# Layer 1's middle query and key projections by one level of Strassen's scheme, and decode value rows in four column groups

**Profiler page.** The page is one execution under the profiler, slowest core; times in us unless marked ns, Lnnn a source line. Parts: engine busy times, 40 slices in busy tenths (PEclk is TensorE's granted clock), DMA queues, the critical chain, the costliest instruction groups (busy, mean ns, idle before and its releaser), DMA issues. The chain is left out here.

```text
span 3587.4 us, 44774 instructions
## 1 busy us (share of the span) xinstructions
PE 3361.9 (94%) x18040; PEld 2472.6 (69%) x18040; DVE 1667.4 (46%) x3907; ACT 631.4 (18%) x1640; POOL 94.6 (3%) x138
## 2 busy tenths in 40 slices
PE   8999999766989999999999999999997999999997
PEld 5675566554557777776787767766754777777686
DVE  0315555687254333357770213223546343335777
ACT  1214322233120000000030211112323000000002
POOL 0000000011000000000000000001210000000000
PEclk9999999899999999999999999999998999999998
DMA  3120001397321111111221111212300111101122
GB/s 136 35 59 1 2 14 65 146 349 300 135 77 48 47 41 41 47 54 68 84 77 59 61 61 52 84 48 83 114 19 24 59 35 47 47 35 62 65 89 103
DMA packets 63529, 266.55 MB, mean 74 GB/s; under 512 B 6288, under 2 KB 24728, under 8 KB 52352
## 3 DMA queue, kind: packets, MB, share of 16 engines
q1 hardware_dynamic: 55072, 176.94, 14.3%
q0 software_dynamic: 8288, 87.30, 6.5%
HBM read 246.29 MB, written 17.93 MB: 74 GB/s over the span
## 5 line engine op out<-in xcount | busy, mean ns | idle before, releaser
L512 PE MATMUL ps<-arena 128*128 128x344 f32 (+1 forms) x4928 | 1082.8, 383 | 22.5 <-ACT arena L560 12.0
L512 PEld LDWEIGHTS ps<-arena 128*128 128x128 f32 x4928 | 832.1, 191 | 273.8 <-issue 25.5
L766 PE MATMUL ps<-arena 128*128 128x344 f32 (+1 forms) x2464 | 539.5, 381 | 1.5 <-DVE arena L685 1.5
L766 PEld LDWEIGHTS ps<-arena 128*128 128x128 f32 x2464 | 414.6, 190 | 127.2 <-DVE arena L685 3.4
L2041 PE MATMUL ps<-arena 128*128 128x344 f32 x1152 | 352.7, 463 | 15.0 <-ACT arena L352 5.7
L2041 PEld LDWEIGHTS ps<-arena 128*128 128x128 f32 x1152 | 219.8, 194 | 133.6 <-issue 22.0
L216 PE MATMUL ps<-arena 128*128 128x344 f32 x672 | 199.0, 459 | 9.5 <-DMA arena<-in_w_a 9.5
L2052 PE MATMUL ps<-arena 128*128 128x256 f32 (+1 forms) x864 | 206.4, 395 | 0.0
L2052 PEld LDWEIGHTS ps<-arena 128*128 128x128 f32 (+1 forms) x864 | 178.7, 263 | 24.4 <-issue 6.5
L562 ACT ACTIVATE arena<-arena 128x688 f32<-128x688 f32 (+1 forms) x88 | 55.7, 633 | 757.2 <-DVE arena L624 757.2
L216 PEld LDWEIGHTS ps<-arena 128*128 128x128 f32 x672 | 129.6, 193 | 78.1 <-DMA arena<-in_w_a 9.5
(11 more groups left out here) (327 smaller groups left out, 3569.0 us busy)
## 6 DMA issues: line engine op xcount, KB each, us to landing
arena<-in_w_fi SPq DMA_DIRECT2D x44, 1024.0 KB, 4.8
arena<-in_w_fo SPq DMA_DIRECT2D x16, 1536.0 KB, 6.3
arena<-in_w_fo SPq DMA_DIRECT2D x16, 1280.0 KB, 5.6
arena<-in_w_out_a SPq DMA_DIRECT2D x24, 512.0 KB, 3.5
arena<-in_w_qk SPq DMA_DIRECT2D x24, 512.0 KB, 3.5
arena<-in_c SPq DMA_DIRECT2D x6, 2048.0 KB, 11.5
arena<-in_x SPq DMA_DIRECT2D x6, 1376.0 KB, 10.6
arena<-in_w_a SPq DMA_DIRECT2D x14, 512.0 KB, 3.4
```

Of the source, the lines that this page charges most:

```text
L512: mm = pe.matmul(ps[:, BANK[p], 0:HALF[s]], prod[j][p][0], prod[j][p][1], start=(j == 0), stop=(j == 3))
L766: mm = pe.matmul(ps[:, BANK[p], 0:HALF[s]], prod[p][0], prod[p][1], start=(j == 0), stop=(j == NKP - 1))
```

**Old kernel.**

- median of three runs: 3597.78 us
- profiled execution, its own time: 3589.17 us
- its span: 3587.4 us
- mean granted TensorE clock: 0.973 of full speed
- TensorE matmul busy: 3361.9 us, 94% of the span
- VectorE busy: 1667.4 us, 46%
- ScalarE busy: 631.4 us, 18%
- busy in 1968 to 2450 us, 482 us of half groups 1 to 4: TensorE, VectorE, ScalarE: 465.7, 113.2, 86.0 us

**Computes.**

```python
def odd_mixer(x, bufs, w_in, w_out):
    qkv = (x @ w_in).reshape(b_sz, l_len, 3, DIL_GROUPS, DIL_HPG, DIL_HD)
    for g, (window, dil) in enumerate(DIL_PAIRS):
        q, k, v = qkv[:, :, 0, g], qkv[:, :, 1, g], qkv[:, :, 2, g]
        if bufs is None:
            o, lse = dilated_band_attention(q, k, v, window, dil, slopes[g])
        else:
            o, lse = dilated_gather_attention(q, k, v, bufs[g], window, dil, slopes[g])
        ...
```

**Modification.** Half groups 1 to 4 (`SPLIT`) no longer compute 12 tiles of eight matmuls. Two tiles of a kind (a pair: the two query tiles or the two key tiles) and one chunk of 344 tokens, split into halves of 172, form one unit of seven products of four matmuls of 172 columns. A unit is two dense steps: part 0 has p1, p2, p6 and part 1 has p7, p5, p3, p4. The products take turns on banks 6 and 7. ScalarE copies p1 to SBUF; VectorE adds the others up and writes the results into the packed tiles. Before a chunk, VectorE makes four combinations of its tokens (128 x 688 each), and before a pair four of its weights (128 x 512 each), at fixed steps of the list (`dve_split_ahead`). A split half group loads its weights in three transfers of 1 MB where there were four of 512 KB and one of 1 MB. The decode value rows, in both layers, send their eight matmuls to four column groups of TensorE, with 8 output rows in each, and VectorE adds the four parts up; ScalarE copied them in layer 1 before.

```diff
+        def pe_decode_rows(pe, bank, sl, w):
+
+            for kk in range(KD // 4):
+                for j in range(4):
+                    mm = pe.matmul(ps[32 * j:32 * j + DEC, bank, 0:256], X[:, 4 * kk + j, sl], w[:, 4 * kk + j, :],
+                                   start=(kk == 0), stop=(kk == KD // 4 - 1))
+            return mm
+
+        def dve_decode_rows(dve, bank, dst):
+
+            link("dve", dve, dve.tensor_copy(dst, ps[0:DEC, bank, 0:256]))
+            for j in range(1, 4):
+                ins = dve.tensor_tensor(dst, dst, ps[32 * j:32 * j + DEC, bank, 0:256], ALU.add)
+                if j < 3:
+                    link("dve", dve, ins)
+            return ins
...
+        SPLIT = (1, 2, 3, 4)
+        NY = 6 * len(SPLIT)
...
+        TCD = at(o - 1024 - 12 * OW, 4, 4 * SQ).rearrange("p c (k t) -> p c k t", k=4)
+        WCD = [at(A_L + 2048 * q, 4, 4 * P).rearrange("p c (k n) -> p c k n", k=4) for q in range(2)]
...
+        PARTS = (("p1", "p2", "p6"), ("p7", "p5", "p3", "p4"))
...
+        def product_slot(y, p):
+
+            n = 7 * y + PLACE[p]
+            return ps[:, 6 + n % 2, 0:SQ]
+
+        def slot_free(pe, y, p):
+
+            n = 7 * y + PLACE[p] - 2
+            if n >= 7 * (y - y % 6):
+                z, q = n // 7, D_ORDER[n % 7]
+                if q == "p1":
+                    pe.wait_ge(st_g, G_AT + z + 1)
+                else:
+                    pe.wait_ge(st_e, E_AT + 7 * z + D_FREES[q])
...
+        def pe_split(pe, i, d):
...
+            for p in PARTS[part]:
+                slot_free(pe, y, p)
+                if p in SUM_W:
+                    pe.wait_ge(st_w, W_AT + 4 * (2 * (i - 1) + pr) + SUM_W[p])
+                if p in SUM_T:
+                    pe.wait_ge(st_t, T_AT + 4 * (NCH * (i - 1) + c) + SUM_T[p])
+                for j in range(4):
+                    mm = pe.matmul(product_slot(y, p), prod[j][p][0], prod[j][p][1], start=(j == 0), stop=(j == 3))
+                mm.then_inc(st_m, 1)
+
+        def act_split(act, i, d):
+
+            y = pair_chunk(i, d)
+            act.wait_ge(st_m, M_AT + 7 * y + 1)
+            if y:
+                act.wait_ge(st_e, E_AT + 7 * (y - 1) + 2)
+            act.copy(D_P, product_slot(y, "p1")).then_inc(st_g, 1)
+
+        def dve_split(dve, i, d):
...
+            if part == 0:
+                dve.wait_ge(st_m, m + 2)
+                dve.wait_ge(st_g, G_AT + y + 1)
+                placed(0, t1, D_P, "p2")
+                dve.wait_ge(st_m, m + 3)
+                dve.wait_ge(st_e, e)
+                dve.tensor_tensor(D_U, D_P, out["p6"], ALU.add).then_inc(st_e, 1)
+                return
+            dve.wait_ge(st_m, m + 4)
+            dve.wait_ge(st_e, e + 2)
+            dve.tensor_tensor(D_V, D_U, out["p7"], ALU.add).then_inc(st_e, 1)
+            dve.wait_ge(st_m, m + 5)
+            dve.tensor_tensor(D_X, D_U, out["p5"], ALU.add).then_inc(st_e, 1)
+            dve.wait_ge(st_e, e + 3)
+            placed(1, t2, D_V, "p5")
+            dve.wait_ge(st_m, m + 6)
+            dve.wait_ge(st_e, e + 4)
+            placed(0, t2, D_X, "p3")
+            dve.wait_ge(st_m, m + 7)
+            placed(1, t1, D_V, "p4")
+
+        def dve_split_tokens(dve, i, c):
...
+            dve.tensor_tensor(TCD[:, CT1], b12, b11, ALU.subtract).then_inc(st_t, 1)
+            dve.wait_ge(st_t, t + 1)
+            dve.tensor_tensor(TCD[:, CT2], b22, TCD[:, CT1], ALU.subtract).then_inc(st_t, 1)
+            dve.tensor_tensor(TCD[:, CT3], b22, b12, ALU.subtract).then_inc(st_t, 1)
+            dve.wait_ge(st_t, t + 2)
+            dve.tensor_tensor(TCD[:, CT4], b21, TCD[:, CT2], ALU.subtract).then_inc(st_t, 1)
...
+        def dve_split_ahead(dve, i, d):
+
+            if i + 1 in SPLIT and d == TILES + 6:
+                dve_split_weights(dve, i + 1, 0)
+            if i + 1 in SPLIT and d == (TILES - 1 if i in SPLIT else TILES + 7):
+                dve_split_tokens(dve, i + 1, 0)
+            if i in SPLIT and d == 0:
+                dve_split_weights(dve, i, 1)
+            if i in SPLIT and d in (3, 7):
+                dve_split_tokens(dve, i, d // 4 + 1)
+
         def pe_dense(pe, i, d):
+            if split_step(i, d):
+                return pe_split(pe, i, d)
...
-                for k in range(KD):
-                    mm = pe.matmul(ps[0:P if tt < NT else DEC, b, 0:256], X[:, k, block_slice(g, tt)], w[:, k, :],
-                                   start=(k == 0), stop=(k == KD - 1))
+                if tt == NT:
+                    mm = pe_decode_rows(pe, b, block_slice(g, tt), w)
+                else:
+                    for k in range(KD):
+                        mm = pe.matmul(ps[:, b, 0:256], X[:, k, block_slice(g, tt)], w[:, k, :],
+                                       start=(k == 0), stop=(k == KD - 1))
```

More of the change, by code:

```diff
@@ L261, in pe_rows @@
                         pe.wait_ge(tok_free, rb + n - 1)
-                    for k in range(KD):
-                        mm = pe.matmul(ps[0:m, 6 + n % 2, 0:256], X[:, k, sl], w[:, k, :],
-                                       start=(k == 0), stop=(k == KD - 1))
+                    if tt == NT:
+                        mm = pe_decode_rows(pe, 6 + n % 2, sl, w)
+                    else:
+                        for k in range(KD):
+                            mm = pe.matmul(ps[0:m, 6 + n % 2, 0:256], X[:, k, sl], w[:, k, :],
+                                           start=(k == 0), stop=(k == KD - 1))
                     mm.then_inc(tok_ready, 1)
@@ L272, in dve_rows @@
                 dve.wait_ge(tok_ready, rb + n + 1)
-                dve.tensor_copy(dst[0:m, tt, half * 256:half * 256 + 256],
-                                ps[0:m, 6 + n % 2, 0:256]).then_inc(tok_free, 1)
+                if tt == NT:
+                    dve_decode_rows(dve, 6 + n % 2, dst[0:DEC, tt, half * 256:half * 256 + 256]).then_inc(tok_free, 1)
+                else:
+                    dve.tensor_copy(dst[0:m, tt, half * 256:half * 256 + 256],
+                                    ps[0:m, 6 + n % 2, 0:256]).then_inc(tok_free, 1)
         ROWS = 2 * (NT + 1)
@@ L428, in build @@
         NQ = 2 * KF
-        M_IN = [l * 7 * (NQ + 8) for l in range(2)]
+        SPLIT = (1, 2, 3, 4)
+        NY = 6 * len(SPLIT)
+        M_AT, E_AT, W_AT, T_AT, G_AT = 7 * (NQ + 8), 7 * NQ + 88, 4 * KF + 32 * NKP, 16 * NKP + 12, 2 * NQ + 8
+        M_IN = [l * (M_AT + 7 * NY) for l in range(2)]
         M_OUT = [m + 7 * NQ for m in M_IN]
-        E_IN = [l * (7 * NQ + 11 * 8) for l in range(2)]
+        E_IN = [l * (E_AT + 7 * NY) for l in range(2)]
         E_OUT = [e + 7 * NQ for e in E_IN]
-        W_IN = [l * (4 * KF + 4 * NKP * 8) for l in range(2)]
+        W_IN = [l * (W_AT + 4 * 2 * len(SPLIT)) for l in range(2)]
         W_OUT = [w + 4 * KF for w in W_IN]
-        T_IN = [l * (8 + 4 * NKP * 4 + 4) for l in range(2)]
+        T_IN = [l * (T_AT + 4 * NCH * len(SPLIT)) for l in range(2)]
         T_OUT = [t + 8 for t in T_IN]
-        G_IN = [l * (2 * NQ + 8) for l in range(2)]
+        G_IN = [l * (G_AT + NY) for l in range(2)]
         G_OUT = [g + 2 * NQ for g in G_IN]
@@ L1830, in build @@
         OR = [at(o + q * 3 * OW, 3, OW) for q in range(4)]; o += 12 * OW
-        OE = at(o, 2, 512); o += 1024
+        OE = at(o, 2, 512)
+        SQ = C // 2
+        D_P, D_U, D_X, D_V = (at(o + q * SQ, SQ) for q in range(4)); o += 1024
         assert o <= A_END, o
+        TCD = at(o - 1024 - 12 * OW, 4, 4 * SQ).rearrange("p c (k t) -> p c k t", k=4)
+        assert 16 * SQ <= 12 * OW
+        WCD = [at(A_L + 2048 * q, 4, 4 * P).rearrange("p c (k n) -> p c k n", k=4) for q in range(2)]
         QS, VS = at(A_CONST + 2 * P, 3, 512), at(A_CONST + 2 * P + 1536, 3, 512)
@@ L1863, in packed_block, with packed_views @@
             return slice(blk * P, (blk + 1) * P)
[L1865 to L1877, removed]
+        def packed_views(i, p, t0, n):
             g = HALVES[i][0]
@@ L1881, in packed_copies, with packed_part @@
             if d == 1:
-                return copy(QK[i % 2][:, p, chunk(c)], ps[:, b, 0:C])
+                return [(QK[i % 2][:, p, t0:t0 + n], 0, n, 1)]
             dst = QK[i % 2][:, p, 0:SEQ].rearrange("p (n r i) -> p n r i", r=d, i=P)
[L1884 to L1887, removed]
+            t, end, out = t0, min(t0 + n, SEQ), []
+            while t < end:
+                nb, x = divmod(t, P * d)
+                i0, r = divmod(x, d)
+                left = min(end, (nb + 1) * P * d) - t
+                nr = min(d - r, left) if r or left < d else d
+                ni = left // d if nr == d else 1
+                out.append((dst[:, nb, r:r + nr, i0:i0 + ni], t - t0, ni * nr, nr))
+                t += ni * nr
+            if t0 + n > SEQ:
+                out.append((QK[i % 2][:, p, SEQ:t0 + n], SEQ - t0, t0 + n - SEQ, 1))
+            return out
+        def packed_part(x, first, n, r):
+            x = x[:, first:first + n]
```

(159 more changed lines are left out.)

**Effect.** Change in run time: +0.52%.

The kernel became slower: 3613.68 us against 3593.16 us, both medians of nine runs (the 3597.78 us of before were three of these nine), a ratio of 1.0052 with a 95% interval of 1.0040 to 1.0063. The profiled execution took 3611.08 us, its span 3609.2 us (before: 3587.4 us). TensorE's matmuls were busy 3339.2 us instead of 3361.9 us, VectorE 1791.4 us instead of 1667.4 us.

What follows compares the result with a forecast made beforehand. TensorE was taken to bound the stretch where the change acts. The terms -23 - 15 + 28 were summed to -10 us, from 3598 to about 3586 us, with 3562 to 3614 us in 8 of 10 cases.

Steps and rivals of the forecast that it cites:

- Decode rows, 15 us left of 21: Eight decode rows: 2.6 us saved on each, 21 us, of which 6 lost waiting for four dependent VectorE operations.
- Fewer columns, 23 us: Four middle half groups: 168 matmuls of 172 columns replace 96 of 344, saving 6 us each, 23 us for four.
- Waits, 25 to 35 us back: Split half groups: bank waits at score steps, with weight combinations and the half groups' ends, give back 25 to 35 us.
- 14 places of about 1 us: Score step before a first part: p1's copy follows ScalarE's exponentials, 3.4 us against TensorE's 2.4 us of p1 and p2.
- about 4 us in five of them: Where token combinations, four operations of over 0.69 us each, also run just before the score step: about 4 us lost.
- the scatter of the three runs: Three times of the kernel before scatter by 16 us; given with the step from -10 us to about 3586 us.
- The way to slower that was named: Split stretch: VectorE becomes the limit, every score step costs 4 us instead of 1, about 3625 us; chance of slower 0.20.

**Why the prediction was wrong.**

The prediction was 3586 us against 3598 us, a little faster; the kernel took 3613.68 us against 3593.16 us before (nine runs each). The main cause is the order of work around a score step. ScalarE copied the first product of a unit, p1, out of one of only two PSUM banks, and in its list this copy stood behind the exponentials of a score step, which themselves waited for VectorE's mask, and that in five places for 3.5 us of token combinations. TensorE idled 23.2 us in 14 such waits and ran at the lower clock behind four of the five long ones. With the combinations of a half group's second and third chunk moved behind the mask, and nothing else changed, the kernel took 0.9994 of the time before, instead of 1.0052: some 21 us less. With p1 copied by VectorE and those combinations cut to 4 of 172 columns, which leaves most of that work out, it took 0.9956. The forecast saw these waits, and priced them nearly right; it failed in two other terms, the lower clock behind the waits, which it put at nothing, and the gain from the decode rows, which it took too large.

Point by point, as the forecast summed it (-23 for fewer columns, -15 for the decode rows, +28 for waits):

- *The clock: not in the sum at all.* This is the first failing step: a wait was priced by its length alone. TensorE's busy time in the units' stretches fell by 9.3 us and not by 19 us; the difference, about 10 us, is matmuls at the lower clock. Five products that take 6.10 us undisturbed took 9.08 us behind one wait of 3.62 us and 7.78 us behind another; two more waits of 3.43 us had 3.5 us and more at 0.56 and 0.57 behind them. That is about 8 of the 10 us, an estimate from these rows; the rest lies at the half groups' starts.
- *Decode rows, 15 us left of 21.* The second failing step. Alone they brought 5.7 us (0.9983). On TensorE the row is as short as forecast, 1.05 us for 3.6 us, but the row's eviction moved from ScalarE to VectorE and became four dependent operations of 1.7 us. At half group 4's end that pushed a 4.4 us reduction and the key copy behind it, and TensorE waited 4.18 us where it had not waited before; at half group 2's end, where TensorE already waited 4.06 us for VectorE, it only waited sooner. The two rows of layer 0 brought nothing that can be seen: layer 1 began at 1861.5 us after, 1859.5 us before, in a part of the kernel whose length differs by more than their 5 us between profiles. The Trainium skill, page "TensorEngine Tiling (Array Packing)", section "PSUM Bottleneck", warns that tiling speeds up TensorE and not the emptying of PSUM. The trace agrees: 1.05 us of matmuls stand against 1.7 us of eviction.
- *Fewer columns, 23 us.* Near. Undisturbed and from start to start, 28 matmuls of 172 columns took 8.58 us (0.306 us each; in other places 20 took 5.94 us, 0.297 each, as forecast) and 16 of 344 columns 9.35 us (0.584 us each), so four half groups save at least 4 x (96 x 0.584 - 168 x 0.306) = 19 us. No kernel that did all the work showed it as a gain: the four query and key stretches took 272.3 us before, 274.5 us with the combinations behind the mask, 280.1 us with p1 on VectorE, and 258.1 us only with p1 on VectorE and most of the combinations left out.
- *Waits, 25 to 35 us back.* Right in kind and count and near in size: the forecast had 14 places of about 1 us, about 4 us in five of them. Measured were five of 3.4 to 3.6 us and nine of 0.6 to 0.7 us. With four waits for p7's eviction (3.5 us) and one of 4.3 us at half group 1's start, idle time in these stretches grew by 32 us. That one is again an order: TensorE went on as soon as VectorE had evicted p2, and p2 stood behind the decode row's four operations and the copies of the keys.
- *The sum itself.* It makes -10 us, which from 3598 us is 3588 us; the scatter of the three runs gives no reason for the other 2 us. And 28 us is less than the 14 places alone make at their own prices, 9 x 1 + 5 x 4 = 29 us. Neither decides the direction.
- *The way to slower that was named,* VectorE as the limit of the stretch, is not what happened: VectorE was busy less than half of the four stretches, and 24 more copies on it, with p1 taken from ScalarE, made the kernel some 19 us faster than the whole change. With the same work in another order the loss was gone.

Together: -19 + 32 + 10 = +23 us in the query and key stretches (22.7 measured). In the value and key stretches the units alone, with decode rows as before, cost 5.8 us, and the decode rows won 4.3 us of it back. The stretches ahead of these and behind them, up to the output projection, became 3.9 us shorter. That makes about 20 us, against 20.5 us by the medians.

Two things stay open. What each long wait would cost without the lower clock was not measured apart. And no kernel had both orders put right, p1 on VectorE and the combinations behind the mask, with all the work kept; so it is not shown that the units can be faster than the tiles here.

**What to carry to other kernels.**

When a unit of work becomes four times shorter but keeps its two output banks, the time in which a bank must be emptied becomes four times shorter too: look in the lists of the evicting engines for everything that can stand ahead of that copy (here exponentials that wait for a mask that waits for combinations), and move it behind, before counting the saved matmuls. Here that alone brought the kernel back to where it had been (0.9994), and no further. A wait on TensorE should be priced with the slower matmuls that may follow it, as the rows show them, not by its length alone: here 3.62 us of waiting cost up to 3 us more behind it. Moving an eviction to another engine moves everything that stands behind it there, and the costliest neighbour (here a 4.4 us reduction, and a wait of 4.18 us behind it) can take more than the saving.

**What the runs showed of the hardware.**

- After idle stretches of 3.4 to 4.7 us the granted clock was often at the lower level: 0.50 over the 3.5 us behind a wait of 3.62 us, 0.56 behind one of 3.43 us. Behind another wait of 3.56 us it stayed at 1.00. In the kernel with p1 copied by VectorE one wait of 2.00 us was followed by 0.55 over 3.5 us and another of 2.00 us by 1.00. So a wait's length alone did not decide it here.
- Four column groups side by side took 1.05 us for eight matmuls with 8 stationary and 256 moving columns, against 3.62 us one after another, a factor of 3.4.
